# Encoder block with a chunked RWKV-7 scan: VectorE's addition to Q and G moved ahead of the decays of the next unit

## The edit

In VectorE's list of a slot, `qg` (two additions that read the PSUM bank of TensorE's `qg` product) moves in front of `decays` (the running sums of the log decays and the elementwise work beside them). No instruction is added or removed, and the lists of the other engines stay as they are. The completion counts that other engines wait for are computed from the list, and so follow the new order.

```diff
-DVE_SLOT = (("ab", "v"), ("xadd", "u"), ("ak", "v"), ("decays", "w"), ("qg", "u"), ("operands", "w"), ("state", "u"))
+DVE_SLOT = (("ab", "v"), ("xadd", "u"), ("ak", "v"), ("qg", "u"), ("decays", "w"), ("operands", "w"), ("state", "u"))
```

## What the kernel has to compute

```python
def rwkv7_bidir_scan(r, w, k, v, kk, a):
    '''All inputs (2, B, S, H, N) float32 (direction-major, each direction in its own time order).'''
    def step(state, inp):
        r_t, w_t, k_t, v_t, kk_t, a_t = inp
        sa = jnp.einsum('zbhvk,zbhk->zbhv', state, -kk_t)
        state = (state * w_t[..., None, :] + sa[..., :, None] * (kk_t * a_t)[..., None, :]
                 + v_t[..., :, None] * k_t[..., None, :])
        y = jnp.einsum('zbhvk,zbhk->zbhv', state, r_t)
        return state, y
...
w_log = -jax.nn.softplus(-(decay_w0 + jnp.einsum('bsr,zrc->zbsc', jnp.tanh(w_lo), decay_w2))) - 0.5
decay = jnp.exp(-jnp.exp(w_log))
...
wkv = rwkv7_bidir_scan(dir_stack(r_h, r_h), dir_stack(decay_h[0], decay_h[1]), ...)
wkv = wkv[0] + jnp.flip(wkv[1], axis=1)
```

## Baseline

| what | value |
|---|---|
| time, median of 3 runs | 3535.35 us (3525.96 to 3536.68) |
| the profiled execution's own time | 3531.09 us |
| its span | 3529.4 us |
| TensorE (PE) busy over the span | 3445.0 us, 98% |
| VectorE (DVE) busy | 1593.3 us, 45% |
| ScalarE (ACT) busy | 1112.2 us, 32% |
| GpSimd (POOL) busy | 1685.0 us, 48% |
| mean granted TensorE clock | 0.989 of full speed |
| first and last `qg` addition of VectorE | 1097.2 and 1694.2 us |
| 1300 to 1500 us of the span: PE, DVE, ACT, POOL busy | 193.63, 164.84, 101.56, 173.46 us |

### One profiled run, no edit

One profiled execution on the slowest core, in us unless ns is written; L12 is line 12 of the kernel. 1 busy time (PEld: TensorE's weight loads), 2 busy tenths in 40 slices (PEclk: granted clock), 3 DMA queues, 4 the chain that ended last, 5 costly groups with the idle time before them and its releaser, 6 DMA issues.

```text
span 3529.4 us, 43830 instructions
## 1 busy us (share of the span) xinstructions
PE 3445.0 (98%) x16535; PEld 2803.1 (79%) x16535; DVE 1593.3 (45%) x1890; ACT 1112.2 (32%) x1757; POOL 1685.0 (48%) x1429
## 2 busy tenths in 40 slices
PE   8999999999999999999799999999999999999999
PEld 6777777777777888888578878888888888888887
DVE  4455545555567877874344443311331133203321
ACT  4333324444234554553342232211221222112211
POOL 4333333333338888887275434444444444344443
PEclk9999999999999999999899999999999999999999
DMA  6344434433354555553543423333332333333323
GB/s 193 108 137 123 131 116 145 118 113 91 96 154 119 129 127 146 126 133 89 205 138 113 121 88 95 95 90 112 95 95 83 108 95 96 90 103 100 99 85 105
DMA packets 757677, 406.25 MB, mean 115 GB/s; under 512 B 191695, under 2 KB 718219, under 8 KB 757035
## 3 DMA queue, kind: packets, MB, share of 16 engines
q1 hardware_dynamic: 757546, 404.53, 40.3%
HBM read 345.73 MB, written 58.72 MB: 115 GB/s over the span
## 4 chain that ended last, share of the span: by engine, by line
PE 50%; DVE 1%; ACT 0%; DMA 0%; POOL 0%; issue 0%; SPq 0%; DVEq 0%; ACTq 0%; POOLq 0%
PE f_bank L149 15%; PE f_bank L151 15%; PE f_bank L150 15%; PE f_bank L1865 1%; PE f_bank L1866 1%; PE f_bank L1867 1%; DMA act_plain<-yt 0%; PE f_bank L1898 0%; PE f_bank L1874 0%; POOL w_lo_b L140 0%; DVE hid_plain L2322 0%; ACT w_hi_b L133 0%; PE f_bank L1878 0%; DVE act_rounded L2276 0%; PE f_bank L1981 0%
## 5 line engine op out<-in xcount | busy, mean ns | idle before, releaser
L140 POOL TENSOR_TENSOR w_lo_b<-w_raw_b,w_hi_b 128x2048 fp32r<-128x2048 f32 (+1 forms) x168 | 684.7, 4076 | 925.0 <-ACT w_hi_b L133 925.0
L149 PE MATMUL f_bank<-act_rounded,w_lo_b 128*128 128x512 f32 x1664 | 648.6, 390 | 9.1 <-DVE act_rounded L2276 6.6
L150 PE MATMUL f_bank<-act_rounded,w_hi_b 128*128 128x512 f32 x1664 | 648.1, 389 | 0.0
L151 PE MATMUL f_bank<-act_rounded,w_hi_b 128*128 128x512 f32 x1664 | 647.9, 389 | 0.0
L1260 POOL TENSOR_TENSOR ring_w_rounded<-ring_w_plain,ring_w_hi 128x1024 fp32r<-128x1024 f32 x138 | 331.8, 2406 | 626.4 <-ACT ring_w_hi L1273 626.4
L133 ACT CAST w_hi_b<-w_raw_b 128x2048 fp32r<-128x2048 f32 (+1 forms) x168 | 286.4, 1705 | 838.3 <-PE f_bank L151 828.0
L1555 PE MATMUL slab_ps<-h_hi,ring_w_rounded 128*128 128x512 f32 x1088 | 451.4, 415 | 5.1 <-POOL ring_w_rounded L1260 2.6
L1557 PE MATMUL slab_ps<-h_hi,ring_w_hi 128*128 128x512 f32 x1088 | 426.2, 392 | 0.0
L1556 PE MATMUL slab_ps<-h_lo,ring_w_hi 128*128 128x512 f32 x1088 | 426.2, 392 | 0.0
L149 PEld LDWEIGHTS f_bank<-act_rounded,w_lo_b 128*128 128x128 f32 x1664 | 312.6, 188 | 75.4 <-DVE act_rounded L2276 5.3
L151 PEld LDWEIGHTS f_bank<-act_rounded,w_hi_b 128*128 128x128 f32 x1664 | 312.7, 188 | 65.3
(11 more groups left out here) (347 smaller groups left out, 5275.9 us busy)
## 6 DMA issues: line engine op xcount, KB each, us to landing
ring_w_plain<-in_w_in_dram SPq DMA_DIRECT2D x190, 512.0 KB, 4.1
w_raw_b<-in_w_ffn_gate_dram SPq DMA_DIRECT2D x44, 1024.0 KB, 5.2
w_raw_b<-in_w_ffn_up_dram SPq DMA_DIRECT2D x44, 1024.0 KB, 5.1
w_raw_b<-in_w_ffn_down_dram SPq DMA_DIRECT2D x64, 704.0 KB, 4.5
zt<-slab_out SPq DMA_DIRECT2D x65, 256.0 KB, 4.4
w_raw_b<-in_w_out_dram SPq DMA_DIRECT2D x16, 1024.0 KB, 5.5
zt<-lout SPq DMA_DIRECT2D x40, 256.0 KB, 4.6
b_in<-zt SPq DMA_DIRECT2D x80, 128.0 KB, 3.5
```

The costliest lines, as they stand in the source:

```text
L140: pool.tensor_tensor(g.w_lo[n.slot][:, 0:k, :], g.w_raw[n.slot][:, 0:k, :], g.w_hi[n.slot][:, 0:k, :].bitcast(F32), ALU.subtract).then_inc ...
L149: pe.matmul(bank, wl, hi[:, ka, :], start=start and j == 0, stop=False)
L150: pe.matmul(bank, wh, lo[:, ka, :], start=False, stop=False)
L151: ins = pe.matmul(bank, wh, hi[:, ka, :], start=False, stop=stop and j == len(ks) - 1)
```

## Forecast, written ahead of the run

The prediction took TensorE to bound the scan, so only its waits could change. A loss of 8 us less 2 to 3 us gained at yh made plus 5 to 6 us: 3541 us, range 3530 to 3555.

## On the chip

The edit cost 0.56% of the run time.

The changed kernel takes 3553.78 us (median of 5 runs, 3546.79 to 3556.44) against 3528.83 us for the kernel before, run beside it: a ratio of 1.0056, 95% interval 1.004 to 1.0073, so slower by about 20 us by the ratio (25 by the medians).

A forecast was written before the change was run, and what follows sets the result against it.

The forecast's parts named there:

- its own sum: Whole kernel: 8 us lost over 27 slots, less 2 to 3 us gained at yh, plus 5 to 6 us, 0.2%.
- What bounds the scan: Scan, 1300 to 1500 us: TensorE bounds it, busy 193.63 of 200 us, its waits a few microseconds in all.
- The decays go behind the qg product, and the operands come 1.1 us later: VectorE after the qg product: addition 0.74 us, then decays 3.65 us; operands at 1419.95 instead of 1418.85 us.
- TensorE's ab product waits about 0.5 us: TensorE's ab product, started at 1419.39 us: later operands use up its 0.5 us of slack, so it waits about 0.5 us.
- 0.3 us for each of 27 slots, 8 us: The 27 slots holding both stages: 0.3 us lost in each, 8 us, as shorter decays fit into the slack.
- 2 to 3 us gained at the yh product: TensorE's yh product (L811), 3.4 us of waits: an earlier addition wins back 2 to 3 us.
- The rival: VectorE's chain from qg product to next xadd sets every slot: 0.7 us in each of 27, 3554 us; slower had 0.36.

## Looking back

### Why the prediction's range held and its "no change" did not

The forecast was 3541 us, in effect no change, with a range of 3530 to 3555 us; 3553.78 us was measured. The range held, near its upper end, where the prediction had put a rival of 3554 us; its own sum did not.

The main cause: VectorE used to make the next unit's decays while TensorE was still working toward the qg product. Behind the addition they run in series with it, and in every even slot VectorE's work then forms one chain (addition, decays, operands, bonus terms) whose last result TensorE waits for in the next, odd slot: it sums there the bonus terms, which four VectorE instructions at the end of the even slot have made. A period runs from the end of TensorE's qg product in one slot to that in the next, and an odd period ends in an odd slot. TensorE's waits for the bonus terms rose from 5.7 to 20.4 us, and the 14 odd periods with bonus terms grew by 24.9 us together. The kernel became slower by 0.56% (0.40 to 0.73%).

- **What bounds the scan.** Said: TensorE, with few microseconds of waiting. That held as an average, 20.1 us idle of 597.1. It hid that the slots are of two kinds. In the period from 1524.37 to 1546.55 us, 22.18 us long, VectorE was busy for 21.39 us; it, not TensorE, had no time to spare there. Two windows of the kernel before, the period with bonus terms and the one after it (stretch, length, busy time and instructions of PE, PEld, DVE, ACT and POOL, granted clock, DMA share, GB/s):

```profile
1524.37:1546.55 22.18, 19.89 (x138) 17.42 (x136) 21.39 (x35) 10.94 (x26) 19.83 (x31) 1.00 0.54 138
1546.55:1565.30 18.75, 18.75 (x136) 17.27 (x134) 12.79 (x24) 10.03 (x25) 16.12 (x34) 1.00 0.57 134
```

- **The decays go behind the qg product, and the operands come 1.1 us later.** The mechanism was right and the size near. From the end of the qg product to the first operand it was 3.24 us in even slots and 3.25 in odd ones before, and 4.71 and 3.78 after: 1.5 and 0.5 us later on average. In the even slot from which the 1.1 us were worked out it was 1.8 us.
- **TensorE's ab product waits about 0.5 us.** It waits 3.9 us in the whole scan, five times, all in odd periods, and 1.00 us in the slot that the estimate was made from. This was not where most of the loss lay: with three of the four bonus instructions left out it still waited 3.8 us, and the order cost 0.12% instead of 0.56%. With the addition first in the odd slots alone, operands came 0.5 us later there and the time stayed (ratio 1.0001, interval 0.9991 to 1.0012).
- **0.3 us for each of 27 slots, 8 us.** This is the step that failed. The delay is 1.8 us on average in each of the 14 periods that end in an odd slot and nothing in the others (-1.4 us in 13). The prediction saw that the bonus terms keep VectorE busy up to its next stage, xadd, for which TensorE's x3 product waits, but gave that case no price. It did not follow the chain to the bonus sum, which mostly comes before x3: the waits of the bonus sum grew by 14.7 us, those of x3 by 3.3. Two runs show the place: with the new order in even slots alone, whose VectorE work ends with the bonus terms, the whole loss is there (ratio 1.0046); and with three of the four bonus instructions left out in both orders, the difference in TensorE's idle time falls from 14.5 to 0.9 us and that in time from 0.56% to 0.12%. What the remaining 0.12% come from is not shown.
- **2 to 3 us gained at the yh product.** This product waits for the addition itself. Its waits fell by 6.7 us, more than was said, and no gain is seen. They sat in the four longest odd periods. With only the last two decay instructions moved behind the addition, those waits fell from 6.7 to 0.9 us and the waits for the bonus terms rose from 5.7 to 13.3 us; the kernel was no faster (ratio 1.0019, interval 1.0009 to 1.0028).
- **The clock was not in the sum.** After waits of 3.11 and 3.52 us in two odd periods the granted clock of those periods was 0.87, where both had 1.00 before; two more fell to 0.92. The kernel before had two such periods in its trace, others than these, so the net counts: TensorE's busy time in the scan rose by 5.4 us in that trace and by 1.5 us in a second one, of which 4.6 and 0.3 us lie in the periods with a lowered clock; the idle time was the same in both (34.5 and 34.7 us).
- **The rival** gave 3554 us for a VectorE loop, from the qg product to the next xadd, that costs 0.7 us in each of 27 slots; 3553.78 us was measured. Its engine was right and its spread was not: the loop binds every second slot, by 1.8 us on average, and mostly ends at the bonus sum and not at xadd. That the two times agree is luck, as 24.9 us in 14 periods and 5.0 us less in the others come near to 27 times 0.7. A slower kernel had a chance of 0.36 against 0.57 for no change, too low: the working took one even slot with 0.5 us of slack for all.

### What to carry to other kernels

In this kernel's in-order list, work that stood ahead of a wait was free as long as the wait lasted; moved behind it, it was paid by what the engine hands over last, here the bonus terms of the next slot (14.7 us of added waits). Follow the moved work to the end of the engine's list in each kind of slot, and compare busy time with the length of the period for each kind, since the mean over the stretch (82% for VectorE between 1300 and 1500 us) hides a period at 96%. Ask also where a consumer that is released earlier waits next: here it was on the same engine, and 5.8 us less at the yh product became 7.6 us more at the bonus sum when only the last two decay instructions moved.

### What the hardware showed that was not expected

**The clock can fall after a wait.** In the changed kernel TensorE's bonus sum waited 3.52 us, up to 1564.58 us. The rows of TensorE around it:

```profile
1560.44 0.39 PE L744 MATMUL gbank<-h_lo,ring_w_hi 128*128 128x512 f32 x1
1560.67 0.40 PE L745 MATMUL gbank<-h_hi,ring_w_hi 128*128 128x512 f32 x1
1564.58 1.22 PE L835 MATMUL gbank<-b_in,head_ones 128*128 128x256 f32 x2 [3.52 <-DVE b_in L635]
1565.60 1.91 PE L768 MATMUL sbank<-x,low 128*128 128x128 f32 x8
...
1569.44 0.63 PE L744 MATMUL gbank<-h_lo,ring_w_hi 128*128 128x512 f32 x1
1569.87 0.63 PE L745 MATMUL gbank<-h_hi,ring_w_hi 128*128 128x512 f32 x1
...
1572.41 0.40 PE L744 MATMUL gbank<-h_lo,ring_w_hi 128*128 128x512 f32 x1
1572.65 0.39 PE L745 MATMUL gbank<-h_hi,ring_w_hi 128*128 128x512 f32 x1
```

The window of that period, to be held against the one from 1524.37 us above:

```profile
1548.56:1574.62 26.06, 22.54 (x138) 20.17 (x136) 19.89 (x30) 11.06 (x26) 21.61 (x42) 0.87 0.50 130
```

Before the wait products of 512 columns start 0.23 us apart (1560.44 to 1560.67), behind it 0.43 us apart (1569.44 to 1569.87), and soon afterwards 0.24 us apart (1572.41 to 1572.65), that is at the higher, the lower and again the higher of the two levels, 1.2 and 2.4 GHz. The same 138 matmuls took 22.54 us of TensorE instead of 19.89. So 1.23 us of the 3.88 us by which this period grew are added idle time (3.52 us of it now, 2.29 before) and 2.65 us are clock. The Trainium skill ("TensorE: Matmul & The Clock Gate", Part 1) gives 426.7 ns from start to start at the lower clock and 215.7 ns at the higher one for 512 columns; the trace agrees at the lower clock (0.43 us) and lies a little above at the higher one (0.23 and 0.24 us). Not every such wait was followed by a fall: one of 3.31 us left its period at 1.00, while two periods with a longest wait of 1.85 us fell to 0.92.

**The decays have more than one price.** The product b, an instruction of the decays with two SBUF operands, takes 0.40 us in one slot and 0.81 in another. VectorE in the changed kernel:

```profile
1532.15 0.40 DVE L684 TENSOR_TENSOR b<-kk_in,ic_in 128x256 f32<-128x256 f32 x1
...
1550.12 0.81 DVE L684 TENSOR_TENSOR b<-kk_in,ic_in 128x256 f32<-128x256 f32 x1
```

GpSimd around these two:

```profile
1531.38 0.23 POOL L427 TENSOR_TENSOR blocks<-blocks,inv_step 32x30 f32<-32x30 f32 x1
1532.93 0.15 POOL L418 MEMSET blocks<- 32x32 f32 x1 [1.32 <-DMA blocks<-nb]
...
1549.72 0.92 POOL L427 TENSOR_TENSOR blocks<-blocks,inv_step 32x238 f32<-32x238 f32 x1
1550.72 0.67 POOL L424 TENSOR_TENSOR inv_step<-blocks 32x240 f32<-32x240 f32 x1
```

The short one falls into a gap of GpSimd, the long one beside its work on the inverse. The price also goes with the width of that work: beside GpSimd instructions of 30 to 58 columns b took 0.41 to 0.45 us in this trace (1371.67 and 1291.15 us, for example), beside those of 130 columns 0.63 us, and beside those of 184 to 240 columns 0.72 to 0.85 us. The first of the two additions to Q and G, with one operand in PSUM, took 0.407 to 0.424 us in all 64 executions in the traces of the kernel before and the changed one, 51 of them with GpSimd at work for over half of their time. The Trainium skill ("SBUF — State Buffer", Who interferes with whom) says that a VectorE instruction with two SBUF inputs contends with a GpSimd instruction that reads SBUF, and that one with at most one SBUF input does not, outside the modes in which VectorE uses two ports; these rows agree with it, and no run here took GpSimd's work away to test it. The moved work is dear just in the even slots, whose chain is the long one: b took 0.76 to 0.85 us there and 0.40 to 0.63 us in the odd ones.
